# Products of the identity in front of TensorE's waits in a hybrid decoder step

**Profile.** The page is one execution under the profiler, slowest core; times in us unless marked ns, Lnnn a source line. Parts: engine busy times, 40 slices in busy tenths (PEclk is TensorE's granted clock), DMA queues, the critical chain, the costliest instruction groups (busy, mean ns, idle before and its releaser), DMA issues.

```text
span 2514.2 us, 42103 instructions
## 1 busy us (share of the span) xinstructions
PE 2390.9 (95%) x17899; PEld 2274.9 (90%) x17899; DVE 1744.8 (69%) x2243; ACT 1008.9 (40%) x1403; POOL 113.3 (5%) x231
## 2 busy tenths in 40 slices
PE   6999999999988899999999999999989889999998
PEld 6999999999866799999999899999975569999998
DVE  6878778785267467878684678786854636877867
ACT  5534333543324453334243534342435635433422
POOL 1000000000034000000000100000101110000000
PEclk9999999999888999999999999999997989999999
DMA  5233232222224123223233232332412231322332
GB/s 187 62 112 93 68 110 68 71 68 85 62 77 132 53 64 105 68 85 104 81 99 99 87 93 73 100 98 68 151 51 80 95 104 53 110 76 85 97 88 72
DMA packets 293342, 221.95 MB, mean 88 GB/s; under 512 B 15590, under 2 KB 285166, under 8 KB 293156
## 3 DMA queue, kind: packets, MB, share of 16 engines
q1 hardware_dynamic: 283300, 186.29, 24.8%
q0 software_dynamic: 9856, 32.99, 3.9%
HBM read 206.78 MB, written 12.45 MB: 87 GB/s over the span
## 4 chain that ended last, share of the span: by engine, by line
PE 70%; DVE 19%; ACT 4%; issue 3%; DMA 3%; SPq 0%; POOL 0%; DVEq 0%; ACTq 0%
PE psum L1328 22%; PE psum L1264 20%; PE psum L639 10%; PE psum L664 6%; DVE wlo L1097 4%; DMA raw<-in_w_ffn_up 2%; PE psum L2816 1%; PE psum L1996 1%; PE psum L677 1%; PE psum L1250 1%; DVE raw L1116 1%; DVE raw L1114 1%; DVE mixed L1433 1%; DVE hs_lo L1437 1%; DVE raw L1111 1%
## 5 line engine op out<-in xcount | busy, mean ns | idle before, releaser
L1092 ACT ACTIVATE whi<-raw 128x1024 fp32r<-128x1024 f32 (+2 forms) x424 | 409.1, 974 | 722.0 <-PE psum L1328 337.7
L1097 DVE TENSOR_TENSOR wlo<-raw,whi 128x1024 fp32r<-128x1024 f32 (+2 forms) x424 | 473.5, 1118 | 158.4 <-ACT whi L1092 158.4
L1264 PE MATMUL psum<-act_hi,whi 128*128 128x288 f32 x1040 | 306.6, 295 | 5.0 <-DVE wlo L1097 5.0
L1264 PE MATMUL psum<-act_lo,whi 128*128 128x288 f32 x1040 | 306.0, 294 | 0.0
L1264 PE MATMUL psum<-act_hi,wlo 128*128 128x288 f32 x1040 | 306.0, 294 | 0.0
L1328 PE MATMUL psum<-hs_hi,whi 128*128 128x288 f32 x1408 | 303.1, 296 | 2.0 <-DVE hs_lo L1437 1.9
L1328 PE MATMUL psum<-hs_lo,whi 128*128 128x288 f32 x1408 | 302.6, 296 | 0.0
L1328 PE MATMUL psum<-hs_hi,wlo 128*128 128x288 f32 x1408 | 302.4, 296 | 0.0
L1264 PE MATMUL psum<-bx_hi,whi 128*128 128x288 f32 x960 | 285.9, 298 | 7.4 <-DVE wlo L1097 4.1
L1264 PE MATMUL psum<-bx_lo,whi 128*128 128x288 f32 x960 | 283.2, 295 | 0.0
L1264 PE MATMUL psum<-bx_hi,wlo 128*128 128x288 f32 x960 | 282.5, 294 | 0.0
(11 more groups left out here) (488 smaller groups left out, 4712.3 us busy)
## 6 DMA issues: line engine op xcount, KB each, us to landing
raw<-in_w_ffn_up SPq DMA_DIRECT2D x352, 256.0 KB, 3.5
raw<-in_w_ffn_down SPq DMA_DIRECT2D x96, 384.0 KB, 3.1
raw<-in_w_ffn_down SPq DMA_DIRECT2D x32, 256.0 KB, 2.7
raw<-in_w_out SPq DMA_DIRECT2D x16, 512.0 KB, 4.1
raw<-in_w_in_a SPq DMA_DIRECT2D x14, 512.0 KB, 4.7
raw<-in_w_in_a SPq DMA_DIRECT2D x16, 384.0 KB, 3.9
raw<-in_w_kv SPq DMA_DIRECT2D x12, 512.0 KB, 4.5
vpg<-in_cache_v POOLq DMA_DIRECT2D x16, 384.0 KB, 3.9
```

What stands on the lines that cost most here:

```text
L1092: act.activation(hi_slots[W.slot[v]][:, 0:n], raw_q[quarter][:, 0:n], ACT.Copy).then_inc(S.part_hi, 1)
L1097: dve.tensor_tensor(lo_slots[W.slot[v]][:, 0:n], raw_q[quarter][:, 0:n], hi_slots[W.slot[v]][:, 0:n].bitcast(F32), ALU.subtract).then_inc( ...
L1264: last = pe.matmul(psum[:, bank + s, 0:HALF], w[:, k, s, :], a[name][:, k, :], start=(k == 0 and step == 0), stop=(k == QD - 1 and step == 2))
```

**Timings so far.**

- time, median of 3 runs: 2512.22 us (2506.71 to 2513.52)
- profiled execution: its own time: 2516.4 us
- profiled execution: span of the profile: 2514.2 us
- mean granted TensorE clock: 0.972
- TensorE busy: 2390.9 us, 95%
- VectorE busy: 1744.8 us, 69%
- ScalarE busy: 1008.9 us, 40%
- share of PE in the chain that ended last: 70%

**Computes.**

```python
x = x + 0.5 * swiglu(rms_norm(x, g_ffn1[l]), w_ffn1_up[l], w_ffn1_down[l])
h = rms_norm(x, g_mix[l])
# layer 0: mlstm_scan + memory_attention; layer 1: stick_breaking + memory_attention
x = x + mix @ w_out[l]
x = x + 0.5 * swiglu(rms_norm(x, g_ffn2[l]), w_ffn2_up[l], w_ffn2_down[l])

# stick_breaking
z = jnp.einsum('bqhd,bkhd->bhqk', qb, k).astype(jnp.float32) * scale + bias
log_keep = jnp.where(mask, jax.nn.log_sigmoid(-z), 0.0)
later = lax.cumsum(log_keep, axis=3, reverse=True) - log_keep
a = jnp.where(mask, jnp.exp(jax.nn.log_sigmoid(z) + later), 0.0)
return jnp.einsum('bhqk,bkhd->bqhd', a.astype(v.dtype), v)
```

**Patch.** A helper `keep_clock` issues `n` matmuls on TensorE: the 128x128 identity, in float32r, times itself repeated over up to 512 columns, into a PSUM bank that nobody reads until a later product starts it anew. No wait and no semaphore goes with them. It is called in twelve places, most of them directly in front of a wait, 144 products in all: 14 at the start of two feed-forward blocks, 12 in the mLSTM heads, 47 in the two memory attentions, 6 ahead of the first output projection, 13 with the shared keys, 52 in the samples' stick-breaking attention.

```diff
+        def keep_clock(pe, bank, n, at=0):
+            blocks = (512 - at) // P
+            for _ in range(n):
+                pe.matmul(psum[:, bank, at:at + blocks * P].rearrange("p (b n) -> p b n", b=blocks), ident_r[:, :],
+                          ident_r[:, :].unsqueeze(1).broadcast_to([P, blocks, P]), start=True, stop=True)
...
         def seven_pe(pe, q, W, norm=None):
             def whole_unit(v):
+                if norm is not None and v == 0:
+                    keep_clock(pe, 0, 7)
                 pe.wait_ge(S.part_lo, W.lo(v + 1))
...
         def mla_pe(pe):
                 if h == 0:
                     pe.wait_ge(S.k_scaled, 4)
                     pe.wait_ge(S.tails_ready, 1)
+                else:
+                    keep_clock(pe, 7, 4)
                 big = ident[96:100, 96 + h:97 + h].broadcast_to([4, P])
...
         def mem_attention_pe(pe, l, B):
             pe.wait_ge(S.q_normed, 8 if l else 2)
             if l == 0:
+                keep_clock(pe, 7, 5)
                 pe.wait_ge(S.state_new, HA * NB)
...
             if l:
                 query_sums_pe(pe, 3, 1)
+                keep_clock(pe, 5, 6)
                 query_spread_pe(pe, 3, 1)
...
                 if t + 2 < 4:
                     scores(t + 2)
+                if l == 0 and t == 0:
+                    keep_clock(pe, 7, 10)
                 pe.wait_ge(S.ma_p, i + 1)
...
                 pe.wait_ge(S.ms_qz, l + 1)
+                keep_clock(pe, 3, 3 if l else 7)
                 pe.wait_ge(S.ms_kt, NB * l + 4 * g + 4)
...
             outputs_pe(pe, l, B, 1)
             turn_outputs_pe(pe, l, B, 1)
+            keep_clock(pe, 5, 6)
...
         def out_a_first_pe(pe):
             start_tile(pe, BASE_OUTA, 0)
+            keep_clock(pe, 5, 6)
             pe.wait_ge(S.mix_lo, 6)
...
         def kv_pe(pe, nth, norm):
                 if k < 3:
                     pe.wait_ge(S.region_free0, BASE_FFN[2] // 2)
+                    if k == 0:
+                        keep_clock(pe, 3, 8)
                     pe.wait_ge(S.region_free1, BASE_FFN[2] // 2)
...
+            keep_clock(pe, 7, 5)
             pe.wait_ge(S.kt_copied, 6)
...
         def stick_sample_pe(pe):
                 if d + 1 < ND:
                     turn_keys(2 * d + 2)
+                keep_clock(pe, 6, 8 if d + 1 < ND else 15)
                 turn_weights(d)
                 if d + 1 < ND:
                     turn_keys(2 * d + 3)
                 outputs(d)
+            keep_clock(pe, 5, 4)
             turn_outputs(ND - 1)
+            keep_clock(pe, 5, 9)
```

**Estimate beforehand.** TensorE, busy in 95% of the span, was taken to bound the kernel. The terms 10 + 5 + 5 - 3 = 17 us were raised to 19 us, giving 2493 us, between 2478 and 2508.

**Effect.** Change in run time: -0.4%.

The median went from 2514.33 us (8 runs) to 2504.17 us (8 runs): 10.2 us, a ratio of 0.996 with a 95% interval of 0.9941 to 0.9979. That is a small gain clear of zero, about half of the 19 us of the forecast. (The diff holds thirteen calls of the helper, one more than its description says.) The profiled execution took 2504.69 us with a span of 2503.1 us and a mean granted clock of 0.982, where the kernel before had 2514.2 us and 0.972.

A forecast was written before the change was run, and what follows sets the result against it.

The forecast's parts named there:

- The mechanism: Whole kernel: the added products act on TensorE's granted clock, full at 2.4 GHz and half after stretches with frequent waits.
- 10 us for the prompt's attention: Stick-breaking attention behind the second memory attention: keeping the clock over about 30 us is worth up to 15 us, entered as 10.
- The term for the samples: End of the samples' attention: its last 15 us at half clock and the first products behind it give back 5 us.
- The mLSTM heads and memory attentions, 5 us less 3 us of cost: Some 25 us at half clock, 12 recoverable, taken as 5 because handoffs bind too; the added products cost 3 us.
- The ten products of this attention that were flagged as a cost: First layer's memory attention: the transposes behind them start with no idle time, so they cost 1 to 2 us.
- The way to the other side: Clock falls anyway, each product takes 0.46 us and overruns its wait: some 8 us added, 2520 us; chance of slower 0.06.
- The last 2 us of the forecast: Whole kernel: one kept stretch helps the next, so the sum of 17 us was settled at 19 us.

**Why the prediction was right in its sign and about twice too large.**

**What made the gain.** The 10.2 us come in the main from the samples' stick-breaking attention and the output products behind it, where full clock replaced half clock. With only the 52 added products of that attention, the kernel took 0.9964 of the time before (0.9946 to 0.9982), as much as the whole change with 0.996; with the other 92 alone it took 0.9999 (0.9981 to 1.0018). In the traces the two stages took 114.4 us with the change and 121.7 us before. Of the 52, 39 stand in front of four waits of TensorE on VectorE that added up to 11.2 us and came to 1.5 us, the other 13 in front of two waits of 0.7 and 2.3 us at the end. With the waits filled the clock stays at its full 2.4 GHz, where before it was at half from about 2034 to 2051 us, through the attention's last step and into the first weight products.

The steps of that attention bear out that it is the clock. From one group of turned weights to the next they took 12.0, 12.1 and 10.6 us before and 11.4, 10.6 and 10.6 us with the change; the third is the one whose work had run at full clock before (1.00 from 2020 to 2030 us), and it is the one that did not change. The last, up to the first weight product, took 11.5 us before, at half clock, and 8.7 us after. Together this is the 4.8 us of the attention, and 2.4 us more come from the weight products.

**The mechanism, right.** The forecast said that the products act through the granted clock. The same 144 products, 128 instead of 512 columns wide, gave 0.9997 (0.9983 to 1.0012), with the clock at half in the prompt's attention and at the end of the samples'. Issuing something in a wait is not enough; the work has to be there. The Trainium skill, in "TensorE: Matmul & The Clock Gate", Part 1, puts it that the default state is throttled and that activity releases it; the samples' attention agrees: there the granted clock was 1.00 with TensorE busy for 46.7 of 54 us, and 0.84 on the mean with 40.4 of 59 us. The prompt's attention does not bear it out as simply: before the change the clock stayed at 0.50 from 1910 to 1930 us with TensorE busy throughout.

**The step that failed: 10 us for the prompt's attention.** The forecast read 30 us at half clock off one trace, priced the kept clock at up to 15 us, and entered it with 10 us for its two chances in three. In the trace after, that attention took 83.9 us instead of 85.1: 1.2 us. Two things were wrong with the step.

First, the products ahead of the attention moved the fall of the clock and did not prevent it. The stretch began at full clock, then TensorE outran its partners, two waits of 0.47 and 1.44 us opened that the half clock had hidden, and the clock fell behind them for some 20 us. (In the changed kernel less ten products far ahead, the clock fell behind the first of the two waits already.) With eight more products in those two waits the clock was full from 1900 to 1960 us, the attention took 75.3 us and the kernel 0.9922 of the time before (0.9897 to 0.9947). The same eight in the kernel before, without the products ahead of them, gave 0.9989 (0.9976 to 1.0003), as the clock had fallen before they were reached. So the price of keeping the clock was about right, 8.6 us more by the medians than the change got, but it takes both sets of products, and the forecast had looked at the wait ahead of the stretch only, not at the waits that a full clock would open inside it.

Second, the 30 us were one draw from a wide spread. With only the samples' products in place, nothing near the prompt's attention differed from the kernel before, and its half-clock part was some 10 us: 75.5 us for the attention instead of 85.1. The changed kernel less its ten products far ahead had 77.2 us instead of 83.9. The unchanged kernel's runs go from 2501 to 2522 us, while the kernel with the eight products more stayed within 2491 to 2498 us over six runs. A difference of one stage between two single traces is not worth much here until it is seen again; that the eight products matter rests on the timed runs, and that the 52 do on the timed runs and on eight traces (114.4 to 115.7 us in the two stages in the four with the full-width products, 120.1 to 122.1 us in the four without).

**The term for the samples, too small.** 5 us were forecast, from the last 15 us of the attention and the first products behind it, and there the traces show 5.2 us. The shorter falls further up are gone too, which makes it 7.3 us; on the mean of four traces with the products and four without it is 6.2 us.

**The mLSTM heads and memory attentions, 5 us less 3 us of cost: right in sum by luck.** The forecast expected about 2 us net, from some 25 us at half clock. The mean granted clocks before, 0.86, 0.89 and 0.88 over the heads and the two memory attentions, make an estimated 54 us at half (the share that the mean lacks to 1, times two as half clock lacks half, times the length), and the 0.89, 0.90 and 1.00 after the change 36 us. So there was twice as much as forecast, and 18 us of it went. It gave little. Averaged over the traces with and without the products, the mLSTM heads take 117.8 against 119.8 us, the second memory attention 40.4 against 41.5 us, and the key transposes with the block behind them, which the forecast did not look at, 425.3 against 427.5 us; the first memory attention takes 49.5 against 45.9 us. That is 1.7 us less in sum, but without the key transposes, on which the forecast had no term, it is 0.5 us more, and with the 92 products of all these stages alone the kernel took 0.9999 of the time before.

The 92 kept more of the clock than the 52 (a median of 0.979 over twelve runs against 0.975, with 0.972 and 0.973 before). That this is not worth time where TensorE waits on another engine can be read in the first memory attention: its first scores, before and then after,

```profile
801.75 3.49 PE L2271 MATMUL psum<-mk_all,qm_a 64*128 64x256 f32 x16 [1.32 <-DVE spare_wlo L2222]
807.84 1.74 PE L2271 MATMUL psum<-mk_all,qm_a 64*128 64x256 f32 x8 [2.59 <-ACT ma_e L2371]
```

```profile
802.60 2.00 PE L2283 MATMUL psum<-mk_all,qm_a 64*128 64x256 f32 x16
...
808.72 1.90 PE L2283 MATMUL psum<-mk_all,qm_a 64*128 64x256 f32 x8 [4.12 <-ACT ma_e L2388]
```

took 2.00 us instead of 3.49, the wait on ScalarE behind them grew from 2.59 to 4.12 us, and the next scores began 6.1 us after the first ones both times. The ten products of this attention that were flagged as a cost were one, 3 us from the scores to the transposes where 1 to 2 us were given: the wait behind them was already over, and they ran partly at half clock (3.40 us for ten, where eight in the samples' attention took 2.1 us).

**The way to the other side** that was named, all products at half clock and no clock kept, did not come about: in the samples' attention fifteen products took 3.67 us, 0.24 us each.

The last 2 us of the forecast, added because one kept stretch would help the next, had no row behind them. Such help does exist, in the pair of sets for the prompt's attention, but the change held only one of the two. In the samples' attention none was needed: the 52 products kept its clock without the others.

**What to carry to other kernels.**

Where TensorE runs at half clock behind a wait, filling the wait with unread products can pay if the work behind it is bound by TensorE; put them only in front of waits that are longer than they are, make them wide (512 columns did it here, 128 did not), and look again at the trace after, since a full clock opens waits further on that need filling as well. One set alone may give nothing and the next one all. Do not go by the mean clock: where TensorE waits on another engine, a kept clock only makes the wait longer. Take the size of a half-clock stretch from several executions, for it can be 10 us in one and 30 us in the next with the same instructions.

**What the runs showed of the hardware.**

The granted clock fell here in stretches in which TensorE was never idle for long: before the change the longest single wait in the 14 us ahead of the prompt's fall was 1.27 us, with 7.57 of 10 us busy from 1890 to 1900 us. The window before it had still less work and the full clock:

```profile
1880.00:1890.00 10.00, 6.92 (x72) 1.00 0.07 16
1890.00:1900.00 10.00, 7.57 (x82) 1.00 0.28 92
1900.00:1910.00 10.00, 8.23 (x29) 0.70 0.54 187
...
1920.00:1930.00 10.00, 10.00 (x29) 0.50 0.00 0
```

So in this trace the busy share does not tell when the clock falls, and once down it can stay down under full load: TensorE was busy for all of 1910 to 1930 us at 0.50. In the samples' attention of the changed kernel TensorE reached two groups of page transposes some 4 us earlier than before, and waited there about 0.6 us each for the gather of the keys, which had been hidden before; each wait is less than a tenth of the gain. What makes the half-clock part of the prompt's attention long in one execution and short in another stays open: no run here changed anything that would tell.
